# Mixer products over the whole TensorE array in a hybrid decoder layer

## What was changed

Five products of the mixer take another form. The gates' stationary operand has 128 columns of the weights and no longer 36. The keys are stored twice, each kv head in its own half of the rows of a tile that is zero elsewhere, and the scores contract over 128 rows. The last maximum, carried as a value on four partitions, is spread by a transposition of a broadcast and no longer by a product of ones and a diagonal matrix. The decay rows are spread by 32-bit transpositions of broadcast columns that VectorE has copied out of `scal`, and no longer by products of selection columns. The rebase at chunk 11 does the same. ScalarE copies the transposed keys in two halves; VectorE no longer makes the diagonal matrix, and its gate stage no longer waits for `D` of the chunk before. A few products of the sample group take 128 rows or a broadcast column. The planner's estimates for these stages change with them, and with these the order of the stages.

```diff
-        m('PE', 'gate', 0.55, act('hT', c), has(pe('scal', c - 1)), was(pe('D', c - 1)), reader='DVE')
+        m('PE', 'gate', 0.55, act('hT', c), has(pe('scal', c - 1)), reader='DVE')
-        m('DVE', 'gate', 2.6, ...)
+        m('DVE', 'gate', 2.4, ...)
-        m('PE', 'scal', 0.5 if full else 0.3, dve('gate', c), reader='DVE')
+        m('PE', 'scal', 0.4 if full else 0.25, dve('gate', c), reader='DVE')
-            m('ACT', 'kaT', 0.35, pe('kaT', c))
+            m('ACT', 'kaT', 0.55, pe('kaT', c))
-            m('PE', 'D', 1.4, dve('gate', c), dve('scal', c), ...)
+            m('PE', 'D', 0.75, dve('scal', c), ...)
-            s('PE', 'sc', 0.55, ...)
+            s('PE', 'sc', 0.3, ...)
...
-    kaT3 = [hb(128) for _ in range(3)]
+    kaB = hb(3 * 256).rearrange("p (c k n) -> p c k n", c=3, k=2)
...
-                    m = e.matmul(ps[0:36, 0:128], winv[:, dc, C_F:C_F + 36], hTr[:, dc, :], ...)
+                    m = e.matmul(ps[:, 0:128], winv[:, dc, C_F:C_F + 128], hTr[:, dc, :], ...)
...
                 e.transpose(ps[:, 0:4], gts[:, 2, :], identf[0:4, 0:4])
-                m = e.matmul(ps[:, 4:8], onesf[0:4, :], dg, start=True, stop=True)
+                m = e.transpose(ps[:, 4:8], gts[:, 3, 127:128].to_broadcast([4, 128]), identf[0:4, 0:4])
...
-                e.wait_ge(*dve.at('G', c))
+                e.wait_ge(*dve.at('cp', c))
                 for hd in range(4):
-                    e.matmul(ps[:, hd * 128:(hd + 1) * 128], sel(hd), gts[:, 3, :], start=hd == 0, stop=False)
+                    e.matmul(ps[:, hd * 128:(hd + 1) * 128], SC[c % 2][:, 8 + hd:9 + hd].to_broadcast([128, 128]), identf[:, :], is_transpose=True, start=hd == 0, stop=False)
...
-                    lq = qaT[pr, 2 * (hp % 2) + g_, :]
-                    e.matmul(ps[:, g_ * 256:g_ * 256 + 128], lq, kaT3[(c - 1) % 3][pr, :], start=g_ == 0, stop=False)
-                    m = e.matmul(ps[:, g_ * 256 + 128:g_ * 256 + 256], lq, kaT3[c % 3][pr, :], start=False, stop=g_ == 1)
+                    lq = qaT[:, 2 * (hp % 2) + g_, :]
+                    e.matmul(ps[:, g_ * 256:g_ * 256 + 128], lq, kaB[:, (c - 1) % 3, kv, :], start=g_ == 0, stop=False)
+                    m = e.matmul(ps[:, g_ * 256 + 128:g_ * 256 + 256], lq, kaB[:, c % 3, kv, :], start=False, stop=g_ == 1)
...
-                e.activation(kaT3[c % 3], ps16(b)[:, 0, :], AF.Copy).then_inc(*act.up('kaT', c))
+                for kv in range(2):
+                    a = e.activation(kaB[kv * 64:(kv + 1) * 64, c % 3, kv, :], ps16(b)[kv * 64:(kv + 1) * 64, 0, :], AF.Copy)
+                a.then_inc(*act.up('kaT', c))
...
-                e.tensor_scalar(dg, identf[0:4, 0:4], G_[:, 127:128], None, ALU.mult)
```

More of the change, by code:

```diff
@@ L342, in mixer @@
         m('ACT', 'hT', 1.05, pe('hT', c), *[has(pe(n, c - 1)) for n in ('gate', 'k', 'v')], *[was(pe(n, c - 1)) for n in ('o', 'q', 'ka', 'qa')])
-        m('PE', 'gate', 0.55, act('hT', c), has(pe('scal', c - 1)), was(pe('D', c - 1)), reader='DVE')
+        m('PE', 'gate', 0.55, act('hT', c), has(pe('scal', c - 1)), reader='DVE')
         m('ACT', 'gate', 0.65, pe('gate', c), has(dve('gate', c - 1)), c == FULL and dve('rebase'))
-        m('DVE', 'gate', 2.6, act('gate', c), c == FULL and ('SP', ('bi',)))
+        m('DVE', 'gate', 2.4, act('gate', c), c == FULL and ('SP', ('bi',)))
         m('PE', 'k', 1.75, act('hT', c), has(pe('upd', c - 1)), was(pe('sm', c - 1)), was(pe('kT', c - 1)), reader='ACT')
@@ L365, in mixer @@
             m('ACT', 'kT', 0.6, pe('kT', c), c == FULL and act('fold', 15))
-            m('PE', 'D', 1.4, dve('gate', c), dve('scal', c), was(dve('S', c - 1)), was(dve('rms1', c - 1)), reader='ACT')
+            m('PE', 'D', 0.75, dve('scal', c), was(dve('S', c - 1)), was(dve('rms1', c - 1)), reader='ACT')
             m('ACT', 'D', 1.6, pe('D', c), c == FULL and act('fold', 15))
@@ L399, in mixer @@
             s = lambda e, name, us, *first, **kw: put(e, (name, c, hp), us, *first, rank=r, **kw)
-            s('PE', 'sc', 0.55, act('qaT', c), act('kaT', c), act('kaT', c - 1), act('qa2', c), was(dve('pv', c - 1, hp)), pe('PT', c, hp - 1) if hp else was(pe('PT', c - 1, 3)), reader=act('P', c, hp))
+            s('PE', 'sc', 0.3, act('qaT', c), act('kaT', c), act('kaT', c - 1), act('qa2', c), was(dve('pv', c - 1, hp)), pe('PT', c, hp - 1) if hp else was(pe('PT', c - 1, 3)), reader=act('P', c, hp))
             s('DVE', 'sc', 2.1, pe('sc', c, hp), act('qa2', c))
@@ L594, in write_program @@
     amask = sb("amask_t", [128, 2]); esel = sb("esel_t", [128, 16])
-    epsb = sb("epsb", [128, 1]); onesb = sb("onesb", [128, 128], BF16); onesf = sb("onesf", [128, 128])
+    epsb = sb("epsb", [128, 1]); onesb = sb("onesb", [128, 128], BF16); onef = sb("onef", [128, 1])
     nmc = sb("nmc", [128, 8]); gonc = sb("gonc", [128, 4])
     gkb = sb("gkb", [128, 64]); gkq = sb("gkq", [128, 64])
-    sel = lambda hd: identf[0:4, hd:hd + 1].to_broadcast([4, 128])
     scal = sb("scal", [128, 160])
@@ L603, in write_program @@
     mx = scal[:, 56:64]; negm = scal[:, 64:72]; rsum = scal[:, 72:80]; esnk = scal[:, 80:88]; snkb = scal[:, 88:96]; nsnk = scal[:, 96:104]
-    smc = scal[:, 104:116]; statS = scal[:, 116:120]; nTb = scal[:, 120:122].bitcast(BF16); dg = scal[0:4, 124:128]
+    smc = scal[:, 104:116]; statS = scal[:, 116:120]; nTb = scal[:, 120:122].bitcast(BF16)
     yTs = sb("yTs", [128, 128], BF16)[:, :].rearrange("p (c b) -> p c b", b=NS)
     SC = [sb("sc0", [128, 46]), sb("sc1", [128, 46])]
-    MIXN = 14992
+    MIXN = 15376
     mix = sb("mix", [128, MIXN], BF16)
@@ L627, in write_program @@
     knb = hb(128)
-    kaT3 = [hb(128) for _ in range(3)]
+    kaB = hb(3 * 256).rearrange("p (c k n) -> p c k n", c=3, k=2)
     vA3 = hb(3 * 132).rearrange("p (c h d) -> p c h d", c=3, h=2)
-    at[0] = WHOLE = 7312
+    at[0] = WHOLE = 7696
     SwT = v4(hb(512)); qT = v4(hb(512)); kT = v4(hb(512))
@@ L673, in write_program @@
     prod2 = bufB[:, 2048:3072].rearrange("p (j k) -> p j k", k=128)
-    Qm = bufB[0:NS, 3072:3584].bitcast(BF16).rearrange("p (l f) -> p l f", f=512)
-    Km = bufB[0:NS, 3584:4096].bitcast(BF16).rearrange("p (l f) -> p l f", f=512)
+    QmA = bufB[:, 3072:3584].bitcast(BF16).rearrange("p (l f) -> p l f", f=512); Qm = QmA[0:NS, :, :]
+    KmA = bufB[:, 3584:4096].bitcast(BF16).rearrange("p (l f) -> p l f", f=512); Km = KmA[0:NS, :, :]
     KVh = bufB[:, 0:1024].rearrange("p (b f) -> p b f", f=128)
@@ L1017, in _ @@
                 e.wait_ge(*dve.at('G', FULL - 1))
-                for hd in range(4):
-                    m = e.matmul(ps[:, hd:hd + 1], sel(hd), car[:, 0:1], start=True, stop=True)
-                m.then_inc(*pe.up('rebase'))
+                e.transpose(ps[:, 0:4], car[:, 0:1].to_broadcast([4, 128]), identf[0:4, 0:4]).then_inc(*pe.up('rebase'))
             elif k == 'hT':
@@ L1032, in _ @@
                 for dc in range(8):
-                    m = e.matmul(ps[0:36, 0:128], winv[:, dc, C_F:C_F + 36], hTr[:, dc, :], start=dc == 0, stop=dc == 7)
+                    m = e.matmul(ps[:, 0:128], winv[:, dc, C_F:C_F + 128], hTr[:, dc, :], start=dc == 0, stop=dc == 7)
                 m.then_inc(*pe.up('gate', c))
@@ L1153, in _ @@
                 kv = hp // 2
-                pr = slice(kv * 64, (kv + 1) * 64)
                 take(b, act, 'P', c, hp)
@@ L1237, in _ @@
                 e.wait_ge(*dve.at('s_Km', bt))
-                e.matmul(ps[:, :], onesb[0:NS, :], Qm[:, l_, :], start=True, stop=True).then_inc(*pe.up('s_Q', bt, l_))
+                e.matmul(ps[:, :], onesb[:, :], QmA[:, l_, :], start=True, stop=True).then_inc(*pe.up('s_Q', bt, l_))
             elif k == 's_K':
@@ L1242, in _ @@
                 e.wait_ge(*dve.at('s_Km', bt))
-                e.matmul(ps[:, :], onesb[0:NS, :], Km[:, l_, :], start=True, stop=True).then_inc(*pe.up('s_K', bt, l_))
+                e.matmul(ps[:, :], onesb[:, :], KmA[:, l_, :], start=True, stop=True).then_inc(*pe.up('s_K', bt, l_))
             elif k == 's_sq':
@@ L1246, in _ @@
                 e.wait_ge(*dve.at('s_sq'))
-                e.matmul(ps[:, 0:64], onesf[:, :], sqT, start=True, stop=True).then_inc(*pe.up('s_sq'))
+                e.matmul(ps[:, 0:64], onef[:, :].to_broadcast([128, 128]), sqT, start=True, stop=True).then_inc(*pe.up('s_sq'))
             elif k == 's_qsT':
@@ L1256, in _ @@
                 e.wait_ge(*dve.at('s_Ls'))
-                e.matmul(ps[:, 0:1], Ls, onesf[0:NS, 0:1], start=True, stop=True).then_inc(*pe.up('s_snew'))
+                e.matmul(ps[:, 0:1], Ls, onef[0:NS, :], start=True, stop=True).then_inc(*pe.up('s_snew'))
             elif k == 's_KT':
@@ L1620, in start @@
             e.memset(onesb[:, :], 1.0)
-            e.memset(onesf[:, :], 1.0)
+            e.memset(onef[:, :], 1.0)
             e.wait_ge(*d_const.at(1))
@@ L1681, in _ @@
                 e.memset(vA3.rearrange("p c h d -> p (c h d)"), 1.0)
-                e.memset(kaT3[2], 0.0)
+                e.memset(kaB, 0.0)
```

(6 more changed lines are left out.)

## What the kernel has to compute

```python
# one layer; D=1024, DFF=2816, 4 prompts of 4096 tokens, 128 sample tokens
x = x + 0.5 * swiglu(rms_norm(x), ...)
h = rms_norm(x); proj = h @ w_in     # q,k,v,o (4 heads x 128), gates i,f (4 each), qa (8x64), ka, va (2x64)
# mLSTM, chunks of 128 tokens:
bcum = cumsum(log_f)
log_intra = bcum[t] - bcum[s] + i[s]                   # causal
m_t = max(bcum + m, max_s log_intra)
scores = (q @ k.T) * exp(log_intra - m_t)
h = (exp(bcum + m - m_t) * (C @ q) + scores @ v) / max(|den|, exp(-m_t))
C, n, m = decayed state + the chunk's keys and values  # carried from chunk to chunk
# attention, 8 heads of 64 on 2 kv heads, window 128:
s = q @ k_band.T / 8; p = sink_softmax(s); o = p @ v_band
x = x + concat(mlstm_out, swa_out) @ w_out
x = x + 0.5 * swiglu(rms_norm(x), ...)
```

## Baseline

| what | before |
|---|---|
| time, median of 3 runs (lowest to highest) | 1945.48 us (1943.61 to 1947.32) |
| the profiled execution: span | 1947.7 us (cores 1934.4 to 1947.7) |
| granted TensorE clock, mean of the core, share of full speed | 0.989 |
| TensorE busy | 1838.6 us (94%) |
| VectorE busy | 1287.6 us (66%) |
| ScalarE busy | 1060.6 us (54%) |
| longest wait of TensorE (at L981 for VectorE) | 18.8 us |
| gates (L1033) to the product behind them, one chunk | 935.94 to 936.49 |
| `hT` transpositions (L1026), eight full-array ones | 1130.30 to 1130.76 |
| `scal` in one chunk: L1063, L1064 x2, L1067 x2, next product | 1100.57, 1100.66, 1100.88, 1101.07 |

### Profiler output for the unedited kernel

One profiled execution on the slowest core, in us unless ns is written; L12 is line 12 of the kernel. 1 busy time (PEld: TensorE's weight loads), 2 busy tenths in 40 slices (PEclk: granted clock), 3 DMA queues, 4 the chain that ended last, 5 costly groups with the idle time before them and its releaser, 6 DMA issues.

```text
span 1947.7 us, 45172 instructions; the slowest of 8 cores (1934.4 to 1947.7 us)
## 1 busy us (share of the span) xinstructions
PE 1838.6 (94%) x13005; PEld 1074.0 (55%) x13005; DVE 1287.6 (66%) x3265; ACT 1060.6 (54%) x2328; POOL 172.4 (9%) x270
## 2 busy tenths in 40 slices
PE   4999998998998999999999999999999999999998
PEld 3556554443345555655665655665655565565554
DVE  4442357887974778774677777687765777765444
ACT  4531146532245776665766757766646676664332
POOL 1001000000000000011110101000001000011110
PEclk9999999998998999999999999999999999999999
DMA  9865384446468552546642536542557354376554
GB/s 219 204 140 98 66 216 112 90 88 119 103 160 229 127 99 77 121 120 149 133 86 68 121 78 143 129 88 66 104 107 177 71 120 99 80 146 133 87 100 119
DMA packets 90643, 233.37 MB, mean 120 GB/s; under 512 B 8660, under 2 KB 30472, under 8 KB 89192
## 3 DMA queue, kind: packets, MB, share of 16 engines
q0 software_dynamic: 48048, 137.56, 40.3%
q1 hardware_dynamic: 42360, 92.93, 14.4%
HBM read 313.41 MB, written 45.65 MB: 184 GB/s over the span
## 4 chain that ended last, share of the span: by engine, by line
PE 72%; DVE 12%; ACT 6%; issue 6%; DMA 3%; DVEq 1%; ACTq 0%; SPq 0%
PE ps L1013 18%; PE ps L992 17%; PE ps L999 16%; PE ps L961 8%; PE ps L1195 3%; DVE sb_xr L1671 1%; PE ps L967 1%; DVE sb_sg L1616 1%; DVE sb_mix L1616 1%; DVE sb_scal L1616 1%; DMA sb_wout<-sC 1%; DVE ps L1616 1%; DVE sb_scal L1885 1%; DMA sb_wout<-cV 1%; DMA sb_xr<-xin 1%
## 5 line engine op out<-in xcount | busy, mean ns | idle before, releaser
L992 PE MATMUL ps<-sb_hT,sb_ring 128*128 128x320 bf16 (+5 forms) x2640 | 474.6, 323 | 17.6 <-DVE sb_sg L1616 8.7
L999 PE MATMUL ps<-sb_hT,sb_ring 128*128 128x320 bf16 (+5 forms) x2640 | 471.7, 322 | 8.5 <-DVE sb_sg L1616 4.2
L1013 PE MATMUL ps<-sb_ring,sb_actb 128*128 128x512 bf16 x1892 | 436.1, 381 | 9.8 <-DVE sb_actb L1616 6.0
L992 PEld LDWEIGHTS ps<-sb_hT,sb_ring 128*128 128x128 bf16 x2640 | 252.7, 99 | 174.7 <-issue 30.6
L999 PEld LDWEIGHTS ps<-sb_hT,sb_ring 128*128 128x128 bf16 x2640 | 252.8, 98 | 161.7 <-issue 15.9
L1351 ACT ACTIVATE sb_sg<-ps 128x320 f32<-128x320 f32 (+5 forms) x276 | 132.5, 480 | 329.4 <-PE ps L992 260.9
L1013 PEld LDWEIGHTS ps<-sb_ring,sb_actb 128*128 128x128 bf16 x1892 | 178.5, 98 | 214.0 <-issue 20.8
L1671 DVE SCALAR_TENSOR_TENSOR sb_xr<-ps,sb_xr 128x512 f32<-128x512 f32 x344 | 231.4, 687 | 90.6 <-PE ps L1013 87.9
L1616 DVE TENSOR_TENSOR sb_actb<-sb_sg,ps 128x320 bf16<-128x320 f32 (+4 forms) x330 | 177.2, 537 | 123.3 <-PE ps L999 87.0
L1616 DVE TENSOR_TENSOR sb_sg<-sb_sg,ps 128x320 f32<-128x320 f32 (+5 forms) x276 | 148.8, 539 | 139.9 <-ACT sb_sg L1355 135.2
L961 PE MATMUL ps<-sb_win,sb_mix 128*128 128x512 bf16 (+1 forms) x1024 | 221.2, 361 | 2.3 <-DVE sb_mix L1616 1.0
(11 more groups left out here) (283 smaller groups left out, 2065.9 us busy)
## 6 DMA issues: line engine op xcount, KB each, us to landing
sb_ring<-wgu POOLq DMA_DIRECT2D x110, 512.0 KB, 6.9
sb_ring<-wd POOLq DMA_DIRECT2D x55, 512.0 KB, 7.9
sb_ring<-wgux POOLq DMA_DIRECT2D x44, 512.0 KB, 6.2
y<-sb_xr SPq DMA_DIRECT2D x43, 512.0 KB, 4.2
sb_mix<-win SPq DMA_DIRECT2D x8, 1426.0 KB, 15.3
sb_xr<-xin SPq DMA_DIRECT2D x22, 512.0 KB, 16.0
sb_ring<-wdx POOLq DMA_DIRECT2D x22, 512.0 KB, 5.8
x<-sb_xm SPq DMA_DIRECT2D x14, 512.0 KB, 3.0
```

What stands on the lines that cost most here:

```text
L992: m = e.matmul(ps[:, 0:w], wgu(p, j)[:, 0, dc, :], hTv(p)[:, dc, t0:t0 + w], start=dc == 0, stop=dc == 7)
L999: m = e.matmul(ps[:, 0:w], wgu(p, j)[:, 1, dc, :], hTv(p)[:, dc, t0:t0 + w], start=dc == 0, stop=dc == 7)
L1013: m = e.matmul(ps[0:nt, :], actv[:, jl, i * 128:i * 128 + nt], wd(p, gi, jl)[:, half * 512:(half + 1) * 512], start=jl == 0, stop=jl == nj ...
```

## Forecast, written ahead of the run

The prediction took TensorE to bound the kernel, busy 1838.6 of 1947.7 us. Four terms of 16, 13, 4 and 5 us gave about 38 us, less 2 us for side effects: 1909 us, range 1899 to 1923.

## Timing with the edit

Change in run time: -0.49%.

The changed kernel takes 1936.25 us (median; runs 1935.69 to 1937.37) against 1945.48 us before: ratio 0.9951, 95% interval 0.9937 to 0.9966, or 9.2 us less. In some runs the TensorE clock of one die or both was lower; all figures here are from the runs, or the dies of runs, where it was not.

What follows compares the result with a forecast made beforehand.

Steps and rivals of the forecast that it cites:

- TensorE bounds the kernel, so what shortens one of its products shortens the whole: Whole kernel: TensorE busy 1838.6 of 1947.7 us; a shorter mixer product shortens the whole, as feed-forward products stand ready behind each.
- The sum of the terms: Four changed mixer products, all TensorE's own time: savings of 16, 13, 4 and 5 us, about 38 us together.
- The reading behind the scores: Attention scores, 84 blocks: part of the cost is the height change; transpositions and scores go from 0.64 to about 0.45, 16 us.
- Four decay products: Decay rows in 21 chunks: 1.14 us each, against 0.53 for four 32-bit transpositions; 13 us saved.
- The scalar block, which holds the last maximum: Last maximum: two-pass product of 0.22 us becomes a transposition of about 0.10; 32 x 0.12 = 4 us saved.
- The gates pay at both edges: Gates: 0.55 us plus a start delay of about 0.1, against 0.45 for eight full-array products; 32 x 0.15 = 5 us.
- A new static order lies off the limit, with 2 us for all side effects: Second ScalarE copy per key tile, decay rows' wait for VectorE's copy, and new static order: off the limit, 2 us against.
- The way to the other side: Strongest way to slower: new order places products ahead of unready data, above all at pass borders; waits over 40 us, 1950 us.

## Afterwards

### Why the prediction was right and wrong

The prediction was 1909 us with a range of 1899 to 1923, faster with a chance of 0.95. The kernel became faster, but by 9.2 us and not by 36: 1936.25 us.

**Main cause.** Two things took back most of what TensorE gained. The new products save 36.9 us of TensorE's busy time when the order of the stages is kept, but only 19.2 us of the cores' mean span (the kernel then takes 1926.5 us): idle time grows by 15.3 us, mostly waits for VectorE in the full chunks (26.2 to 37.5 us of the 1080 us stretch). With about 94 us of VectorE's work taken out of both kernels (1287.6 to 1193.4 on the page) the same products save 30.3 us and those waits grow by only 1.2. Second, the planner's new estimates give another static order, and that order costs time by itself: the old products in it take 1960 to 1963 us, 15 to 18 more than before; with VectorE cut, the new products take 1902.05 us in it against 1889.86 in the old one. In the whole change TensorE's busy time fell by 33.7 us (1836.7 to 1803.0) and its idle time rose by 19.7 (104.8 to 124.5).

**TensorE bounds the kernel, so what shortens one of its products shortens the whole.** This step failed. 94% busy is an average, and a product that is made shorter saves time only where the next one's data are there. The profile before already said whose turn was next: in the full stretch TensorE waited 39.4 us, 26.2 of it for VectorE, and VectorE was busy for 787 of the 1080 us with chains of dependent operations. TensorE follows a fixed order. Between the product that feeds a chain and the product that needs its result stand a fixed number of other products; when those get shorter and the chain does not, the difference becomes a wait. At the mixer's wide projections the waits for VectorE rose from 2.1 to 6.8 us with the new products in the old order, and with VectorE's work cut there were none. With the scores alone put back to 64 rows in that order, TensorE's busy time rose by 9.6 us, its idle time fell by 6.5, and the mean span rose by 5.4. The Trainium skill ("Perfetto Trace Analysis", section "Optimization Strategies") says to optimise the engine that TensorE waits for when it stands idle; the runs with VectorE cut agree: 25.6 us less of mean span for the old products (1938.5 to 1912.9), 36.7 for the new ones (1919.3 to 1882.6).

**The sum of the terms.** 38 us were forecast as TensorE's own time. Measured were 36.9 in the old order, of which about 3 are a higher clock in that run (0.9912 against 0.9898 of some 1930 us), and 38.6 at equal clocks with VectorE cut (1826.9 to 1788.3). So the sum was about right. The reading behind the scores was right too, and wider than it was put: a block on 64 rows pays where the height changes, at its start and at its end. The first product, and the full-height one behind the last, start 0.15 us behind the start of a product of 128 columns and not 0.056 (behind one of 512 columns 0.31 and not 0.22), and inside a block the steps are 0.056 us at either height. About 80 of the 84 blocks pay at the start and 78 at the end, which makes 80 x 0.096 + 78 x 0.092 = 15 us, where 16 were forecast. Yet with the scores alone put back busy time rose by 9.6 us; some 2 of the missing 5 are a higher clock in that run (0.9924 against 0.9912), the rest was not found. Four decay products took 1.08 us and take 0.44, and start 0.09 sooner: 21 x 0.73 = 15 us (13 forecast). The scalar block, which holds the last maximum, fell by 0.16 us in each of 32 chunks (0.50 to 0.34 in a full one), 5 us (4 forecast). The gates pay at both edges for their 36 columns, 0.56 us against 0.45 and a start 0.09 later: 32 x 0.20 = 6 us; the forecast's own terms, 0.55 + 0.1 - 0.45, also give 0.20, not the 0.15 that it went on with. These four add up to 41, somewhat above the busy time measured.

For the decay rows the Trainium skill ("TensorE: Matmul & The Clock Gate", in its glossary's entry on xbus) calls the transposing mode four times as fast for 32-bit data; here a 32-bit product of 4 rows by 128 columns took 1.08/4 = 0.27 us, its share of the late step at the block's end included, and a transposition 0.11, a factor of 2.5. The same page (section "LDWEIGHTS (loading the stationary operand)") says that the load takes as long for few rows as for 128; the trace agrees for the load itself (94 ns for 64 rows, 98 for 128), yet at a change of height the load started 0.15 us behind the start of the product ahead, and between equal heights together with it.

**A new static order lies off the limit, with 2 us for all side effects.** This was far too small. The order cost 13.6 us of mean span with the old products and 10.5 with the new ones and VectorE cut. TensorE waited 8.9 us at three products that wait 1.6 us in the old order (the product of weighted scores and values of the mLSTM heads, the attention's product with the values, and the output projection). Part of it is the clock. The cores' mean granted clock was 0.989 in the new order and 0.991 in the old one with the old products, and 0.990 and 0.992 with the new ones and VectorE cut; the exact means differ by 0.0021 and 0.0025, which is up to 4 and 5 us of the 13.6 and 10.5, as a low clock costs nothing while TensorE waits. Some of these waits had a fall right behind them: in the whole change, behind a 1.9 us wait at the attention's product with the values TensorE ran for 3.4 us at half clock (0.50, 1.2 GHz), and again behind a 1.7 us wait at the output projection, though not behind one of 2.2 us at the first of the three. Which of the changed estimates moves these stages was not tried, nor whether a third set of estimates would cost or give as much, so whether the loss is a fault of these estimates or the luck of one order stays open.

**The way to the other side.** It named products ahead of data that are not ready, with waits up by over 40 us. The kind was right and the size half: idle time rose by 19.7 us (104.8 to 124.5), and part of that is not the order's, as the new products in the old order already wait 15.3 us longer.

### What to carry to other kernels

Before counting a saving on the busiest engine in full, look at what its present waits are for and how busy that engine is in the same stretch; here half of the saving came through at first, and with the second engine's work cut, 30.3 of 38.6 us did. Look at the granted clock of both kernels as well: a difference of 0.001 is 2 us of 1900, and it turns up in busy time. Where a planner orders the stages, a change of its estimates is a change of its own: run the new operations in the old order and the old operations in the new one before judging either. Idle time and busy time of the limiting engine, each against before, tell in one line whether a gain was never there or was given back.

### What the runs showed of the hardware

Four bf16 matmuls that contract over 64 rows stepped by 0.056 us, as over 128 rows with zeros in half of them. What cost was the change: the first of them started 0.15 us behind the start of a full-height transposition of 128 columns and not 0.056, its weight load with it, and so did the full-height product behind the last; behind a full-height product of 512 columns it was 0.31 and not 0.22. Eight products with 36 stationary columns, and not 128, paid the same at both edges (0.149 and 0.152 against 0.056) and nothing inside. A product of 4 rows by 128 columns in 32 bits ran at 0.27 us, against 0.11 us for a 32-bit transposition over the full array, whose stationary operand was a single column broadcast to 128. The granted clock fell to half for 3.4 us right behind waits of TensorE of 1.7 and 1.9 us, and did not behind one of 2.2 us. And the cost or gain of VectorE's work was larger the quicker TensorE was: the same cut of about 94 us gave 25.6 us with the old products and 36.7 us with the new.
